# Split gate weights, split pickers and a scatter moved behind the next layer one: a hybrid decoder layer on one core

## The chip, the cores and the metric

One core of a Trainium2 chip runs the whole kernel. The metric is the device time of one execution in microseconds. Times of single instructions come from one profiled execution; its rows use these names: PE is TensorE (PEld its weight loads), DVE is VectorE, ACT is ScalarE, POOL is GpSimd, SP is the engine that issues most DMAs.

## What is computed

One layer of a decoder trunk for 256 tokens of width 1024, all in float32. A normalised input is multiplied by one wide matrix that gives the operands of three branches (an mLSTM, a forgetting attention, a cross-attention to 256 memory tokens) and their gates; the branches are merged into the residual, and a mixture of 32 experts (top 4 of each token) follows.

```python
h = rmsnorm(x, norm_mix); proj = h @ w_in          # q, k, v, 16 gate columns, merge gates, ...
# mLSTM: input gate (4), forget gate (4); forgetting attention: forget gate (8)
...
t = rmsnorm(x, norm_moe)
def expert_step(acc, p):
    w1, b1, w2, b2, ce = p
    u = t @ w1 + b1
    g = jnp.minimum(u[:, :D_FF], SWIGLU_LIMIT)
    lin = jnp.clip(u[:, D_FF:], -SWIGLU_LIMIT, SWIGLU_LIMIT)
    a = g * jax.nn.sigmoid(SWIGLU_ALPHA * g) * (lin + 1)
    return acc + ce[:, None] * (a @ w2 + b2), None
```

## The kernel before

Every engine has a program of its own, and semaphores order them. There are two parts.

**Projections.** The wide products are cut into 32 units of 1024 x 512 weights, each of two slots, 64 slots in all. A slot's weights arrive in a ring of three buffers; ScalarE rounds them to float32r (L555), VectorE subtracts to get the rest (L839), and TensorE runs 48 passes of transposed output (L1226, 256 columns) or 24 of plain output (L1237, 512 columns): high times high, high times low, low times high. Rounding of slot i+2 waits for the end of slot i, as there are two buffers of split weights. A table STAGES, written by hand, hangs the small steps behind slots: behind slot i each engine first drains slot i and splits slot i+2, and then does its part of the steps listed for i. Among them: the convolution and SiLU of mLSTM's q and k in slots 0 to 7, the gate steps (`gate_tokens` behind slot 1, `gates` behind 3, logarithms, sums and columns behind 4, 5 and 7), the heads of mLSTM from slot 12 and of the forgetting attention from slot 24.

The 16 gate columns of each token are computed by `gate_tokens` (L1257) in plain float32, with h as the stationary operand and 16 columns moving, and transposed by `gates` (L1268), so that a gate is a row over tokens. Each head then adds its gate row to a score tile by a matmul with a "picker" (a tile of 12 rows that has -1 in one row): L1304 for the mLSTM, L1330 and L1332 for the attention. A plain float32 matmul is two instructions on TensorE.

**Experts.** The tokens of an expert are gathered into 64 places, so one pass over the 32 experts is enough here. TensorE's program for expert n (L1438): bias product into banks 0 and 1 (L1444); first layer from four weight loads, two halves of columns side by side (L1414, L1415); bias of the second layer into bank 5; gather of expert n+1's tokens (a matmul with a 0/1 selection, bank 2); transposes of the weighted selection (L1467, bank 6); transposes of the activation (L1472, bank 4); second layer from two weight loads (bank 5); transposes of the gathered rows (L1427, bank 3); and the scatter of the result to the tokens (L1487, four products into banks 7, 4, 5, 2). VectorE clamps the two parts of layer one (L1110, L1112), forms the product (L1115, L1119), prepares the selections, copies the gathered rows with their norm weights (L1102, for which the next expert's first product waits) and adds the scattered result to the residual (L1132). ScalarE does the sigmoid (L775) and copies the gathered rows (L770), the selection (L778), the activation (L781) and the second layer's result (L784) out of PSUM.

SP loads six tiles of 2 MiB per expert. First-layer weights have two sets of buffers (odd and even experts), second-layer weights one. For the first AHEAD = 9 pairs the order on SP's queue is: first layer of expert e+1, then second layer of e, each load waiting for its buffer; for the rest it is first and then second layer of the same expert.

Of the kernel before, what the change touches and what calls it, by code (L numbers as in the profile page):

```python
# [29 lines left out]
AHEAD = 9  # L30
CAP = 64
PUT_BANKS = (7, 4, 5, 2)
# [36 lines left out]
_stage(1, "gate_tokens")  # L69
# [3 lines left out]
_stage(7, "gate_columns")  # L73
_stage(19, "mem_turn")
# [14 lines left out]
for _h in range(CA_H):  # L89
# [6 lines left out]
    4: [("x", 0), ("gtok", 0), ("gates", 0)] + [("ml_s", h) for h in range(4)] + [("mem", 0)]  # L96
# [31 lines left out]
def build(nc, x, mem, norm_mix, w_in, b_ml_gates, conv_ml, ml_head_norm, b_fx_gate, norm_mem,  # L128
# [3 lines left out]
    with ctx:  # L132
# [39 lines left out]
        gtok = sb("gtok", [P, TT, 16])  # L172
# [9 lines left out]
        mrun = sb("mrun", [4, S])  # L182
# [58 lines left out]
        ipre = grow[0:4, :]  # L241
        arow = arow_[0:4, :]
# [4 lines left out]
        pick = part("pick", [12, 12, P])  # L247
# [34 lines left out]
        consts = sem("consts")  # L282
# [69 lines left out]
        def _(sp):  # L352
# [102 lines left out]

        @block.gpsimd
        def _(pool):
# [4 lines left out]
            pool.memset(pick[:, :, :], 0.0).then_inc(pool_step, 1)  # L462
            pool.memset(ones[:, :], 1.0).then_inc(consts, 1)
            pool.memset(mval[:, :, :, ML_DV:ML_DV + 1], 1.0).then_inc(consts, 1)
            pool.wait_ge(pool_step, 4)
# [5 lines left out]
            pool.affine_select(out=pick[:, :, :], in_=pick[:, :, :], compare_op=ALU.not_equal, fill=-1.0,  # L471
                               base=0, pattern=[[-1, 12], [0, P]], channel_multiplier=1).then_inc(consts, 1)
            for c in (0, 256):
# [4 lines left out]
                      allow_small_or_imprecise_dtypes=True).then_inc(consts, 1)  # L478
            for h in range(ML_H):
# [32 lines left out]
        ALL_CONSTS = 9  # L512

        @block.scalar
        def _(act):
# [198 lines left out]
            work = dict(conv_silu=conv_silu, gate_logs=gate_logs, gate_columns=gate_columns, mem_turn=mem_turn, ml_turn=ml_turn,  # L714
# [58 lines left out]
            def expert(r, n):  # L773
                act.wait_ge(gate_ready, n + 1)
                act.activation(sig, gate, ACT.Sigmoid, scale=ALPHA).then_inc(sig_ready, 1)  # L775
                keep_gathered(n + r + 2)
                act.wait_ge(selT_done, n + 1)
                act.activation(selWT, bank[6][:, 0:S].rearrange("p (t n) -> p t n", t=TT),  # L778
                               ACT.Copy).then_inc(selWT_ready, 1)
                act.wait_ge(act_turned, n + 1)  # L780
                act.activation(aT, bank[4][:, :].rearrange("p (q h c) -> p q h c", q=4, h=2),  # L781
                               ACT.Copy).then_inc(aT_ready, 1)
# [25 lines left out]
        def _(dve):  # L808
# [96 lines left out]
            def gate_tokens():  # L905
                dve.wait_ge(filled[4], turn(4, ("gtok", 0)))
                dve.tensor_copy(gtok[:, :, :], bank[4][:, 0:16 * TT].rearrange("p (t g) -> p t g", t=TT)).then_inc(drained[4], 1)

            def gates():
                dve.wait_ge(gateb_in, 48)  # L910
                dve.wait_ge(filled[4], turn(4, ("gates", 0)))
                step(dve.tensor_scalar(ipre, bank[4][0:4, S:2 * S], bI[:, 0:1], None, ALU.add))
                dve.tensor_scalar(fpre, bank[4][0:12, 0:S], bF[:, 0:1], None, ALU.add).then_inc(gate_lin, 1)

            def gate_sums():
# [9 lines left out]
                step(dve.tensor_tensor_scan(mrun[:, :], arow[:, :], arow[:, :], 0.0, ALU.max, ALU.max))  # L925

                dve.tensor_tensor(mrow[:, :], mrun[:, :], cF[0:4, :], ALU.add).then_inc(drained[4], 1)
# [90 lines left out]
            work = dict(conv=conv, conv_silu=conv_silu, gate_tokens=gate_tokens, gates=gates, gate_sums=gate_sums, mem_turn=mem_turn,  # L1018
# [88 lines left out]
            def expert(r, m, mg, p):  # L1107
                e, n = m * 2 + p, mg * 2 + p
                dve.wait_ge(gate_done, n + 1)
                dve.tensor_scalar(gate, bank[0][:, :], LIMIT, None, ALU.min).then_inc(gate_ready, 1)  # L1110
                dve.wait_ge(w1_used[p][3], mg + 1)
                dve.tensor_scalar(lin, bank[1][:, :], LIMIT, -LIMIT, ALU.min, ALU.max).then_inc(ffn_step, 1)  # L1112
# [6 lines left out]
                dve.tensor_tensor(act_out.rearrange("c (q p) -> c p q", q=4), lin.rearrange("c (p q) -> c p q", q=4),  # L1119
                                  sig.rearrange("c (p q) -> c p q", q=4), ALU.mult).then_inc(act_ready, 1)  # L1120
# [6 lines left out]
                take_turned(n + r + 2)  # L1127
                for q, b in enumerate(PUT_BANKS):
                    t, half = q // 2, q % 2
                    dst = xs[:, t, 512 * half:512 * (half + 1)]  # L1130
                    dve.wait_ge(put_done, n * 4 + q + 1)
                    dve.tensor_tensor(dst, bank[b][:, :], dst, ALU.add).then_inc(put_added, 1)  # L1132

            def experts(r):
                select(r, 0)
                select_weighted(r, 0)
                pick_expert(0)
                dve.wait_ge(gather_done, r * (NE + 1) + 1)
                select(r, 1)
                take_turned(r * (NE + 1) + 1)  # L1140
                with dve.Fori(0, NE // 2) as m:
                    for p in range(2):
                        expert(r, m, r * (NE // 2) + m, p)

# [4 lines left out]
                dve.wait_ge(put_added, (r + 1) * (4 * NE) + 4)  # L1149
# [18 lines left out]
        def _(pe):  # L1168
# [88 lines left out]
            def gate_tokens():  # L1257
                pe.wait_ge(gatew_in, 48)
                claim(4, ("gtok", 0))
                for t in range(TT):  # L1260
                    for k in range(KT):
                        for part_of_h in (h_hi, h_lo):
                            ins = mm(bank[4][:, 16 * t:16 * (t + 1)], part_of_h[:, k, P * t:P * (t + 1)].bitcast(F32),  # L1263
                                     wg[:, k, :], start=(k == 0 and part_of_h is h_hi),
                                     stop=(k == KT - 1 and part_of_h is h_lo))
                ins.then_inc(filled[4], 1)

            def gates():  # L1268

                claim(4, ("gates", 0))  # L1270
# [251 lines left out]
```

## Time and profile before

| | us |
|---|---|
| median of 3 runs | 1403.13 (1402.58 to 1403.88) |
| profiled execution, in all | 1406.26 |
| its span, first to last instruction | 1404.4 |
| TensorE busy | 1327.1 (94%) |
| VectorE busy | 479.0 (34%) |
| ScalarE busy | 339.6 (24%) |
| weight loads (queue 1) as share of 16 DMA engines | 81.8% |

The share of busy time is a mean over both parts; what a change in one of them is worth has to be read there, from what an engine waits for. A busy TensorE is one whose instructions overlap in the record, so their starts tell more than their durations.

### The profile page before, as it was taken

The page shows a single profiled execution, that of the slowest core. Times are in us where ns is not written, and L with a number is a line of the kernel's source. Part 1 is how long each engine was busy: PE and PEld are TensorE (multiplying, and loading weights), DVE is VectorE, ACT ScalarE, POOL GpSimd, SP SyncE. Part 2 cuts the span into 40 slices and gives each one's busy share as a digit, 9 for nine tenths or more (in the row PEclk, how much of TensorE's full clock was granted, in tenths as well). Part 3 has the DMA queues.
Part 4 walks back from the last instruction along what each step waited for, and adds up shares of the span by engine and source line. Part 5 has one row for each costly group of instructions (what it writes and reads, how often), then busy time and mean ns, then how long its engine had stood idle before and what let it go on. Part 6 is the DMA issues. An engine that isn't in the chain of part 4 may idle for free.

```text
span 1404.4 us, 16020 instructions
## 1 busy us (share of the span) xinstructions
PE 1327.1 (94%) x6471; PEld 689.7 (49%) x6471; DVE 479.0 (34%) x796; ACT 339.6 (24%) x484; POOL 17.2 (1%) x34
## 2 busy tenths in 40 slices
PE   6999999999998999999999999999999999999996
PEld 6989887988886333333333333333333333333332
DVE  4654645445566122222222222232222322222223
ACT  5554554464353110111101111010110101101102
POOL 1000000000101000000000000000000000000000
PEclk9999999999998899999999999999999999999998
DMA  9353433636559699999999999999699999999992
GB/s 306 137 205 140 162 139 120 227 133 247 190 196 394 283 425 427 429 428 428 429 428 428 429 428 429 428 428 429 281 430 426 428 427 428 428 428 429 429 428 92
DMA packets 68224, 474.93 MB, mean 338 GB/s; under 512 B 8480, under 2 KB 10592, under 8 KB 43616
## 3 DMA queue, kind: packets, MB, share of 16 engines
q1 hardware_dynamic: 66048, 473.01, 81.8%
q10 hardware_dynamic: 2144, 1.47, 0.4%
q8 instruction: 23, 0.38, 0.1%
q14 instruction: 9, 0.07, 0.0%
HBM read 473.42 MB, written 1.05 MB: 338 GB/s over the span
## 4 chain that ended last, share of the span: by engine, by line
PE 88%; DVE 7%; ACT 3%; issue 1%; DMA 1%; SPq 0%; DVEq 0%; ACTq 0%
PE bank L1414 48%; PE bank L1237 17%; PE bank L1226 9%; PE bank L1487 4%; DVE big_a L1119 2%; DVE big_a L1115 2%; DVE big_a L1112 2%; PE bank L1444 2%; PE bank L1472 2%; ACT fxqT L781 1%; ACT p_a L784 1%; PE bank L1415 1%; PE bank L1462 1%; PE bank L1263 1%; DMA ring<-in_w_in 1%
## 5 line engine op out<-in xcount | busy, mean ns | idle before, releaser
L1414 PE MATMUL bank<-place,fxqT 128*64 128x512 f32 x1536 | 682.1, 597 | 24.5 <-ACT fxqT L781 24.5
L1415 PE MATMUL bank<-place,fxqT 128*64 128x512 f32 x1536 | 682.3, 597 | 0.0
L1414 PEld LDWEIGHTS bank<-place,fxqT 128*64 128x64 f32 x1536 | 203.0, 137 | 435.0 <-issue 435.0
L1415 PEld LDWEIGHTS bank<-place,fxqT 128*64 128x64 f32 x1536 | 203.0, 137 | 0.0
L839 DVE TENSOR_TENSOR w_lo<-ring,w_hi 128x2048 fp32r<-128x2048 f32 x64 | 146.7, 2292 | 162.5 <-ACT w_hi L555 162.4
L555 ACT ACTIVATE w_hi<-ring 128x2048 fp32r<-128x2048 f32 x64 | 122.8, 1919 | 167.2 <-PE bank L1237 111.0
L1110 DVE TENSOR_SCALAR big_a<-bank 128x512 f32<-128x512 f32 x32 | 22.1, 692 | 383.3 <-PE bank L1415 383.3
L775 ACT ACTIVATE big_a<-big_a 128x512 f32<-128x512 f32 x32 | 20.2, 632 | 504.3 <-DVE big_a L1110 504.3
L1102 DVE TENSOR_TENSOR fxqT<-bank,g_rows 128x256 f32<-128x256 f32 x66 | 24.9, 420 | 267.1 <-PE bank L1427 267.1
L1237 PE MATMUL bank<-w_hi,h_hi 128*128 128x512 f32 x224 | 88.4, 395 | 0.1
L1237 PE MATMUL bank<-w_hi,h_lo 128*128 128x512 f32 x224 | 87.3, 390 | 0.0
L1237 PE MATMUL bank<-w_lo,h_hi 128*128 128x512 f32 x224 | 87.2, 389 | 0.0
L1132 DVE TENSOR_TENSOR xs<-bank,xs 128x512 f32<-128x512 f32 x128 | 79.5, 684 | 17.1 <-PE bank L1487 17.1
L1226 PE MATMUL bank<-h_hi,w_hi 128*128 128x256 f32 x256 | 75.5, 295 | 2.2 <-DVE h_lo L828 2.2
L784 ACT ACTIVATE p_a<-bank 128x512 f32<-128x512 f32 x32 | 19.1, 597 | 232.3 <-PE bank L1415 232.3
L1226 PE MATMUL bank<-h_lo,w_hi 128*128 128x256 f32 x256 | 74.3, 290 | 0.0
L1226 PE MATMUL bank<-h_hi,w_lo 128*128 128x256 f32 x256 | 74.2, 290 | 0.0
L1487 PE MATMUL bank<-p_a,fxqT 64*128 64x512 f32 x256 | 63.6, 611 | 6.3 <-ACT p_a L784 6.3
L1414 PE MATMUL bank<-big_c,sel 128*64 128x512 f32 x132 | 63.8, 607 | 2.5 <-DVE sel L1082 2.5
L1415 PE MATMUL bank<-big_c,sel 128*64 128x512 f32 x132 | 63.8, 607 | 0.0
L1226 PEld LDWEIGHTS bank<-h_hi,w_hi 128*128 128x128 f32 x256 | 51.2, 200 | 3.0 <-DVE w_lo L839 2.6
L1226 PEld LDWEIGHTS bank<-h_lo,w_hi 128*128 128x128 f32 x256 | 51.1, 200 | 0.1
(259 smaller groups left out, 1299.8 us busy)
## 6 DMA issues: line engine op xcount, KB each, us to landing
place<-in_w_exp_in SPq DMA_DIRECT2D x128, 2048.0 KB, 15.2
place<-in_w_exp_out SPq DMA_DIRECT2D x64, 2048.0 KB, 12.4
ring<-in_w_in SPq DMA_DIRECT2D x19, 2048.0 KB, 7.7
ring<-in_w_branch SPq DMA_DIRECT2D x6, 2048.0 KB, 7.8
ring<-in_w_mem_kv SPq DMA_DIRECT2D x4, 2048.0 KB, 8.0
ring<-in_w_out SPq DMA_DIRECT2D x2, 2048.0 KB, 12.5
ring<-in_w_in SPq DMA_DIRECT2D x2, 1024.0 KB, 8.3
xs<-in_x SPq DMA_DIRECT2D x2, 512.0 KB, 4.3
```

The source lines that it names most:

```text
L555: act.activation(hi, whole, ACT.Copy).then_inc(weights_rounded, 1)
L784: act.activation(yS, bank[5][:, :], ACT.Copy).then_inc(yS_ready, 1)
L839: dve.tensor_tensor(lo, whole, hi.bitcast(F32), ALU.subtract).then_inc(weights_split, 1)
L1112: dve.tensor_scalar(lin, bank[1][:, :], LIMIT, -LIMIT, ALU.min, ALU.max).then_inc(ffn_step, 1)
L1115: dve.scalar_tensor_tensor(out=lin, in0=lin, scalar=1.0, in1=gate, op0=ALU.add, op1=ALU.mult).then_inc(ffn_step, 1)
L1119: dve.tensor_tensor(act_out.rearrange("c (q p) -> c p q", q=4), lin.rearrange("c (p q) -> c p q", q=4), sig.rearrange("c (p q) -> c p q", ...
L1132: dve.tensor_tensor(dst, bank[b][:, :], dst, ALU.add).then_inc(put_added, 1)
L1226: ins = mm(bank[i % 4][:, S * c:S * (c + 1)], stationary, moving, start=(k == 0 and n == 0), stop=(k == KT - 1 and n == 2))
L1237: ins = mm(bank[2 * (UNIT_OF[i] % 2) + c][:, :], stationary, moving, start=(k == 0 and n == 0), stop=(k == KT - 1 and n == 2))
L1414: mm(o[0:CAP, :], lhsT, low, start=start, stop=stop)
L1415: return mm(o[CAP:P, :], lhsT, high, start=start, stop=stop)
L1487: mm(bank[b][:, :], selWT[half, t, :], yS[half, :], start=True, stop=True).then_inc(put_done, 1)
```

## The change

- **Gates.** The 16 gate columns are split into a float32r part and the rest like other weights, on ScalarE and VectorE (`gate_weights`, hung behind slot 2), in tiles `o_hi` and `o_lo` that GpSimd clears first. TensorE multiplies them as the stationary operand with h (`gates`, behind slot 3), which gives the gates transposed at once. `gate_tokens` goes, and so do the transposes.
- **Pickers.** The pickers become float32r tiles of 64 rows with -1 in two places; the gate rows are split in two (`gate_rows`, behind slot 8: two copies by ScalarE, two subtractions by VectorE) and lie in rows 0 and 32 on. GpSimd builds the pickers later, and the start no longer waits for them.
- **Scatter.** The scatter of expert n-1's result moves from the end of expert n-1 to expert n, behind its first layer and gather, into banks 7, 3, 0, 1. For expert 0 it scatters zeros, and one more scatter stands behind the loop. TensorE waits for both clamps before it. The transposes of the activation come ahead of those of the selection. VectorE adds the result right behind the activation's product.
- **Clamps.** VectorE's clamps write in the order of the later transposes, so they read PSUM at every fourth element, and the product is straight.
- **Loads.** SP uses the first order of loads for all experts.

```diff
-AHEAD = 9
 CAP = 64
-PUT_BANKS = (7, 4, 5, 2)
+PUT_BANKS = (7, 3, 0, 1)
...
-_stage(1, "gate_tokens")
+_stage(2, "gate_weights")
 _stage(3, "gates")
 _stage(4, "gate_logs")
 _stage(5, "gate_sums")
 _stage(7, "gate_columns")
+_stage(8, "gate_rows")
...
-            with sp.Fori(0, AHEAD) as m:
+            with sp.Fori(0, NE // 2 - 1) as m:
                 for p in range(2):
                     load_w1_after(m + 1, m * 2 + 2 + p, p)
                     load_w2_after(m * 2 + 1 + p, m * 2 + 1 + p)
-            load_w2_after(2 * AHEAD + 1, 2 * AHEAD + 1)
-            with sp.Fori(AHEAD + 1, NE // 2) as m:
-                load_pair(m, m * 2)
+            load_w2_after(NE - 1, NE - 1)
...
+            pool.wait_ge(consts, ALL_CONSTS)
+            pool.memset(o_hi[:, :, 0:P].bitcast(F32), 0.0).then_inc(rows_zero, 1)
+            pool.memset(o_lo[:, :, 0:P].bitcast(F32), 0.0).then_inc(rows_zero, 1)
+            pool.memset(cFs[:, :].bitcast(F32), 0.0).then_inc(rows_zero, 1)
+            pool.memset(mruns[:, :].bitcast(F32), 0.0).then_inc(rows_zero, 1)
+            pool.memset(pick[:, :, :].bitcast(F32), 0.0).then_inc(pick_built, 1)
...
+            def gate_weights():
+                act.wait_ge(gatew_in, 48)
+                act.wait_ge(rows_zero, 4)
+                act.activation(o_hi[:, :, 0:12], wg[:, :, 0:12], ACT.Copy).then_inc(wg_rounded, 1)
+                act.activation(o_hi[:, :, 32:36], wg[:, :, 12:16], ACT.Copy).then_inc(wg_rounded, 1)
+            def gate_rows():
+                act.wait_ge(drained[4], turn(4, ("gates", 0)))
+                act.activation(mruns[0:4, :], mrun, ACT.Copy).then_inc(rows_rounded, 1)
+                act.activation(cFs[0:12, :], cF[:, :], ACT.Copy).then_inc(rows_rounded, 1)
...
+            def gate_weights():
+                for n, (a, b, c) in enumerate(((0, 12, 0), (32, 36, 12))):
+                    dve.wait_ge(wg_rounded, n + 1)
+                    dve.tensor_tensor(o_lo[:, :, a:b], wg[:, :, c:c + b - a], o_hi[:, :, a:b].bitcast(F32),
+                                      ALU.subtract).then_inc(wg_split, 1)
+            def gate_rows():
+                dve.wait_ge(rows_rounded, 1)
+                dve.tensor_tensor(mruns[32:36, :], mrun, mruns[0:4, :].bitcast(F32), ALU.subtract).then_inc(rows_split, 1)
+                dve.wait_ge(rows_rounded, 2)
+                dve.tensor_tensor(cFs[32:44, :], cF[:, :], cFs[0:12, :].bitcast(F32), ALU.subtract).then_inc(rows_split, 1)
...
-                dve.tensor_scalar(gate, bank[0][:, :], LIMIT, None, ALU.min).then_inc(gate_ready, 1)
+                dve.tensor_scalar(gate.rearrange("c (q p) -> c q p", q=4), bank[0][:, :].rearrange("c (p q) -> c q p", q=4),
+                                  LIMIT, None, ALU.min).then_inc(gate_ready, 1)
                 dve.wait_ge(w1_used[p][3], mg + 1)
-                dve.tensor_scalar(lin, bank[1][:, :], LIMIT, -LIMIT, ALU.min, ALU.max).then_inc(ffn_step, 1)
+                dve.tensor_scalar(lin.rearrange("c (q p) -> c q p", q=4), bank[1][:, :].rearrange("c (p q) -> c q p", q=4),
+                                  LIMIT, -LIMIT, ALU.min, ALU.max).then_inc(ffn_step, 1)
...
-                dve.tensor_tensor(act_out.rearrange("c (q p) -> c p q", q=4), lin.rearrange("c (p q) -> c p q", q=4),
-                                  sig.rearrange("c (p q) -> c p q", q=4), ALU.mult).then_inc(act_ready, 1)
+                dve.tensor_tensor(act_out, lin, sig, ALU.mult).then_inc(act_ready, 1)
+                add_put(n + r)
...
-            def gate_tokens():
-                pe.wait_ge(gatew_in, 48)
-                claim(4, ("gtok", 0))
-                for t in range(TT):
-                    for k in range(KT):
-                        for part_of_h in (h_hi, h_lo):
-                            ins = mm(bank[4][:, 16 * t:16 * (t + 1)], part_of_h[:, k, P * t:P * (t + 1)].bitcast(F32),
-                                     wg[:, k, :], start=(k == 0 and part_of_h is h_hi),
-                                     stop=(k == KT - 1 and part_of_h is h_lo))
-                ins.then_inc(filled[4], 1)
             def gates():
+                pe.wait_ge(wg_split, 2)
                 claim(4, ("gates", 0))
-                for t in range(TT):
-                    pe.transpose(bank[4][0:12, P * t:P * (t + 1)], gtok[:, t, 0:12], ident[:, :])
-                    ins = pe.transpose(bank[4][0:4, S + P * t:S + P * (t + 1)], gtok[:, t, 12:16], ident[:, :])
+                for k in range(KT):
+                    passes = [(o_hi[:, k, 0:P], h_hi[:, k, :]), (o_hi[:, k, 0:P], h_lo[:, k, :]),
+                              (o_lo[:, k, 0:P], h_hi[:, k, :])]
+                    for n, (stationary, moving) in enumerate(passes):
+                        ins = mm(bank[4][:, 0:S], stationary, moving, start=(k == 0 and n == 0),
+                                 stop=(k == KT - 1 and n == 2))
...
-                mm(bank[5][:, 0:256], pick[0:4, h, :], mrun[:, :], start=True, stop=True).then_inc(filled[5], 1)
+                mm(bank[5][:, 0:256], pick[:, h, :], mruns[:, :], start=True, stop=True).then_inc(filled[5], 1)
...
-                mm(bank[4][:, 128:384], pick[:, 4 + h, :], cF[:, :], start=False, stop=True).then_inc(filled[4], 1)
+                mm(bank[4][:, 128:384], pick[:, 4 + h, :], cFs[:, :], start=False, stop=True).then_inc(filled[4], 1)
...
+                pe.wait_ge(put_added, (n + r) * 4 + 4)
...
-                        pe.wait_ge(put_added, n * 4 + 4)
+                        pe.wait_ge(yS_ready, n + r + 1)
                         mm(bank[5][:, :], pick_all, b2split[:, :], start=True, stop=False)
+                gather(n * 2 + r * 4 + 4)
+                pe.wait_ge(gate_ready, n + 1)
+                pe.wait_ge(ffn_step, n * 2 + 1)
+                put(n + r)
+                pe.wait_ge(act_ready, n + 1)
+                for q in range(4):
+                    ins = pe.transpose(bank[4][:, P * q:P * (q + 1)], act_out[:, P * q:P * (q + 1)], ident[:, :])
+                ins.then_inc(act_turned, 1)
                 pe.wait_ge(selW_ready, n * 2 + r * 2 + 2)
-                gather(n * 2 + r * 4 + 4)
                 for t in range(TT):
                     ins = pe.transpose(bank[6][:, P * t:P * (t + 1)],
                                        selW[:, t, :, :].rearrange("p o c -> p (o c)"), ident[:, :])
                 ins.then_inc(selT_done, 1)
-                pe.wait_ge(act_ready, n + 1)
-                for q in range(4):
-                    ins = pe.transpose(bank[4][:, P * q:P * (q + 1)], act_out[:, P * q:P * (q + 1)], ident[:, :])
-                ins.then_inc(act_turned, 1)
                 pe.wait_ge(aT_ready, n + 1)
                 for j in range(W2):
                     pe.wait_ge(w2_in[j], n * 16 + 16)
                         ins = both_halves(bank[5], aT[:, k, j, :], w[:, 0:512], w[:, 512:D], False,
                                           j == W2 - 1 and k == 3)
                     ins.then_inc(w2_used[j], 1)
+                pe.wait_ge(put_added, (n + r) * 4 + 6)
                 turn_gathered(n + r + 2)
-                pe.wait_ge(selWT_ready, n + 1)
-                pe.wait_ge(yS_ready, n + 1)
+            def put(k):
+                pe.wait_ge(selWT_ready, k + 1)
+                pe.wait_ge(yS_ready, k + 1)
...
+                put((r + 1) * NE + r)
+                pe.wait_ge(put_added, (r + 1) * (4 * (NE + 1)) + 4)
```

## Rows read from the trace of the kernel before

**Rows 1.** Chain that ended last, from 90 to 200 us: start, us, what.
```profile
95.89 5.75 PE bank L1226 x48
...
190.70 0.41 PE bank L1330 x2
...
191.75 0.62 PE bank L1332 x2
```

**Rows 2.** Timeline of expert 15, VectorE and TensorE: start, us, engine, line, [idle before].
```profile
900.14 0.74 PE L1444 MATMUL bank<-b1split,pick_e 128*128 128x512 f32 x2
...
913.67 0.69 DVE L1110 TENSOR_SCALAR big_a<-bank 128x512 f32<-128x512 f32 x1 [11.83 <-PE bank L1415]
...
915.39 0.69 DVE L1112 TENSOR_SCALAR big_a<-bank 128x512 f32<-128x512 f32 x1 [1.02 <-PE bank L1415]
...
916.99 0.44 PE L1467 MATMUL bank<-ident,selW 128*128 128x128 f32 x2
...
917.95 0.66 PE L1472 MATMUL bank<-ident,big_a 128*128 128x128 f32 x4 [0.53 <-DVE big_a L1119]
...
919.37 0.64 PE L1414 MATMUL bank<-place,fxqT 128*64 128x512 f32 x1 [0.77 <-ACT fxqT L781]
...
926.39 0.66 PE L1427 MATMUL bank<-ident,fxqT 128*128 128x128 f32 x4
...
927.08 0.76 DVE L1102 TENSOR_TENSOR fxqT<-bank,g_rows 128x256 f32<-128x256 f32 x2 [8.30 <-PE bank L1427]
...
927.24 1.99 PE L1487 MATMUL bank<-p_a,fxqT 64*128 64x512 f32 x8 [0.20 <-ACT p_a L784]
...
929.16 0.50 PE L1444 MATMUL bank<-b1split,pick_e 128*128 128x512 f32 x1
```

**Rows 3.** Windows: stretch, length, busy us (instructions) by engine, granted clock, DMA, GB/s.
```profile
36.00:38.00 2.00, 2.00 (x11) 2.00 (x11) 1.09 (x2) 0.00 (x0) 0.00 (x0) 0.50 0.18 29
...
500.00:1000.00 500.00, 474.78 (x2156) 164.94 (x2154) 123.31 (x255) 57.44 (x94) 0.00 (x0) 1.00 1.01 428
1000.00:1030.00 30.00, 28.52 (x133) 9.93 (x131) 7.53 (x16) 2.70 (x5) 0.00 (x0) 1.00 0.64 264
```

**Rows 4.** The page's slices, 40 of 35.1 us each: rate of the DMAs.
```profile
GB/s 306 137 205 140 162 139 120 227 133 247 190 196 394 283 425 427 429 428 428 429 428 428 429 428 429 428 428 429 281 430 426 428 427 428 428 428 429 429 428 92
```

**Rows 5.** Chain that ended last, from 0 to 53 us.
```profile
29.48 8.63 PE bank L1263 x64
38.11 13.16 PE bank L1226 x96
51.27 0.11 PE bank L1272
```

**Rows 6.** Timeline of VectorE from 26 to 56 us.
```profile
28.59 2.29 DVE L839 TENSOR_TENSOR w_lo<-ring,w_hi 128x2048 fp32r<-128x2048 f32 x1 [9.03 <-ACT w_hi L555]
...
34.20 2.29 DVE L839 TENSOR_TENSOR w_lo<-ring,w_hi 128x2048 fp32r<-128x2048 f32 x1
...
38.45 1.42 DVE L821 TENSOR_SCALAR fxv<-fxv,rstd 128x1024 f32<-128x1024 f32 x2
```

**Rows 7.** Timeline of ScalarE from 22 to 50 us.
```profile
29.58 1.92 ACT L555 ACTIVATE w_hi<-ring 128x2048 fp32r<-128x2048 f32 x1 [0.53 <-PE bank L1226]
```

**Rows 8.** Timeline of GpSimd from the start.
```profile
3.63 1.54 POOL L471 TENSOR_SCALAR_AFFINE_SELECT pick<-pick 12x1536 f32<-12x1536 f32 x1
```

**Rows 9.** Instructions grouped by line: busy us, mean ns of one, idle before.
```profile
L1119 DVE TENSOR_TENSOR big_a<-big_a 128x512 f32<-128x512 f32 x32 | 33.7, 1052 | 1.1
...
L770 ACT ACTIVATE fxqT<-bank 128x512 f32<-128x512 f32 x33 | 19.7, 598 | 74.4 <-PE bank L1415 74.4
```

**Rows 10.** Line L368 (loads of second-layer weights) from 984 to 985.5 us.
```profile
L368 SPq DMA_DIRECT2D place<-in_w_exp_out x1: 333/333/333, 984.6 to 984.6; - x1
...
DMA to landing us min/median/max: 17.0/17.0/17.0
```

**Rows 11.** Line L1444 (two bias products open each expert): first and last start.
```profile
L1444 PE MATMUL bank<-b1split,pick_e x64: 388/496/792, 461.9 to 1364.7; 128*128 128x512 f32 x64
```

More of the change, by code:

```diff
@@ L95 @@
 BANK_USERS = {
-    4: [("x", 0), ("gtok", 0), ("gates", 0)] + [("ml_s", h) for h in range(4)] + [("mem", 0)]
+    4: [("x", 0), ("gates", 0)] + [("ml_s", h) for h in range(4)] + [("mem", 0)]
        + [("fx_s", h) for h in range(8)] + [("ml_y", 0)] + [("ca_s", h) for h in range(4)]
@@ L246, in build @@
         vm = big_e[:, 0:2 * D].rearrange("p (t d) -> p t d", t=TT)
-        pick = part("pick", [12, 12, P])
+        pick = part("pick", [64, 12, P], F32R)
+        cFs = part("cFs", [64, S], F32R)
         fxmask = part("fxmask", [P, 384])
@@ L454, in _ @@
             sp.wait_ge(out_sent, 16 * TT)
+        ALL_CONSTS = 8
         @block.gpsimd
@@ L478, in _ @@
                       allow_small_or_imprecise_dtypes=True).then_inc(consts, 1)
+            pool.wait_ge(consts, ALL_CONSTS)
[4 more added lines that the diff above has]
+            pool.memset(pick[:, :, :].bitcast(F32), 0.0).then_inc(pick_built, 1)
+            for n in range(2):
+                pool.wait_ge(pick_built, n + 1)
+                pool.affine_select(out=pick[:, :, :], in_=pick[:, :, :], compare_op=ALU.not_equal, fill=-1.0,
+                                   base=-32 * n, pattern=[[-1, 12], [0, P]], channel_multiplier=1).then_inc(pick_built, 1)
+            pool.wait_ge(pick_built, 3)
             for h in range(ML_H):
@@ L776, in expert @@
                 keep_gathered(n + r + 2)
+                act.wait_ge(act_turned, n + 1)
+                act.activation(aT, bank[4][:, :].rearrange("p (q h c) -> p q h c", q=4, h=2),
+                               ACT.Copy).then_inc(aT_ready, 1)
                 act.wait_ge(selT_done, n + 1)
@@ L911, in gates @@
                 dve.wait_ge(filled[4], turn(4, ("gates", 0)))
-                step(dve.tensor_scalar(ipre, bank[4][0:4, S:2 * S], bI[:, 0:1], None, ALU.add))
+                step(dve.tensor_copy(ipre, bank[4][32:36, 0:S]))
+                step(dve.tensor_scalar(ipre, ipre, bI[:, 0:1], None, ALU.add))
                 dve.tensor_scalar(fpre, bank[4][0:12, 0:S], bF[:, 0:1], None, ALU.add).then_inc(gate_lin, 1)
@@ L923, in gate_sums @@
                 step(dve.tensor_tensor(arow[:, :], ipre, cF[0:4, :], ALU.subtract))
-                step(dve.tensor_tensor_scan(mrun[:, :], arow[:, :], arow[:, :], 0.0, ALU.max, ALU.max))
-                dve.tensor_tensor(mrow[:, :], mrun[:, :], cF[0:4, :], ALU.add).then_inc(drained[4], 1)
+                step(dve.tensor_tensor_scan(mrun, arow[:, :], arow[:, :], 0.0, ALU.max, ALU.max))
+                dve.tensor_tensor(mrow[:, :], mrun, cF[0:4, :], ALU.add).then_inc(drained[4], 1)
             def mem_turn():
@@ L1016, in ca_scores @@
                 normalise(((0, 256), (256, 512)))
-            work = dict(conv=conv, conv_silu=conv_silu, gate_tokens=gate_tokens, gates=gates, gate_sums=gate_sums, mem_turn=mem_turn,
+            work = dict(conv=conv, conv_silu=conv_silu, gate_weights=gate_weights, gate_rows=gate_rows, gates=gates, gate_sums=gate_sums, mem_turn=mem_turn,
                         ml_scores=ml_scores, ml_norm=ml_norm, ml_scale=ml_scale,
@@ L1376, in ca_values @@
                 ins.then_inc(filled[6], 1)
-            work = dict(gate_tokens=gate_tokens, gates=gates, gate_columns=gate_columns, mem_turn=mem_turn, ml_scores=ml_scores,
+            work = dict(gates=gates, gate_columns=gate_columns, mem_turn=mem_turn, ml_scores=ml_scores,
                         ml_values=ml_values, ml_turn=ml_turn, merge_turn=merge_turn, fx_scores=fx_scores, fx_turn=fx_turn,
```

34 lines of the change are left out of this document (15 added, 19 removed).

## The prediction

> **What bounds the kernel now.** I read the chain of work that ended last, then the timeline of one expert, the windows and the page's slices. The run has two parts. In the projections (to about 442 us) the chain runs on TensorE without a hole: one slot of 48 float32r matmuls takes 5.75 us, and small steps sit between the slots [rows 1]. What TensorE no longer does there is saved, as long as the weight splits on ScalarE and VectorE keep up. In the 32 experts two engines are close to each other. TensorE repeats every 29.02 us (900.14 to 929.16 [rows 2]) and is busy 474.78 of 500 us [rows 3]; the holes are waits for VectorE and ScalarE, none is for a load. The DMA engines meanwhile run at share 1.01 and 428 GB/s [rows 3]. An expert brings six loads of 2 MiB, 12.58 MB: at 428 GB/s that is 4.90 us a load and 29.40 us an expert. So the loads are slower than TensorE by 0.38 us an expert and live off a lead. They stop only once: between 1000 and 1030 us the share is 0.64 and the rate 264 GB/s, the dip to 281 of the slices [rows 3, 4], where the order of loads on SP's queue changes: 0.36 x 30 = 10.8 us without loads, which costs nothing today.
>
> **The change, part by part.** The sum is against the profiled span, 1404.4 us; that execution took 1406.26 us in all, 3.1 us above the median 1403.13 us of the runs shown, and I carry the difference over to the median unchanged.
>
> *Gates.* Removed: 64 small matmuls of 8.63 us and four transposes of 0.11 us (51.27 is the first [rows 5]). During them the granted clock falls to 0.50 [rows 3], the 1.2 GHz level, and the next two slots take 13.16 instead of 11.50 us [rows 1, 5], which I take to go with them. Added: 24 matmuls of a slot's shape, half a slot, 2.9 us. On TensorE alone this gives 8.63 + 0.43 + 1.66 - 2.9 = 7.8 us. But the 8.63 us were also cover. Slot 2 needs the split that VectorE ends at 28.59 + 2.29 = 30.88 [rows 6]; slot 1 ends at 29.48, so TensorE waits 1.4 us. Slots 2 and 3 then run from 30.9 to 42.4. The new gates step waits for the split gate weights, which VectorE makes last of slot 2's work: ScalarE's rounding of 1.92 us behind slot 2, which ends at 36.7 (it starts 0.1 us behind a slot's end, as at 29.58 [rows 7]), the weight split of 2.29 us, the convolution of 3.3 us (30.88 to 34.20 [rows 6]), two small subtractions (0.5, an estimate). 38.75 + 2.29 + 3.35 + 0.5 = 44.9. VectorE's earlier work is done by 38.8: the scaling of the memory rows, 1.42 us [rows 6], moves up to 37.1. TensorE waits 2.5 us, runs the gates to 47.8 and starts slot 4 there instead of at 51.7: **3.9 us** are left of 7.8. Between the ends 0.5 (the clock falls in this wait and costs 3.3 us, twice what it cost above) and 6.4 (no second wait) I take 3.9, which follows VectorE's queue. The small steps that ScalarE and VectorE get at slot 8 lie beside a slot in which TensorE is the late one. GpSimd's clearing of tiles ends well before 39 us, when ScalarE first needs it; if it held VectorE up at the start, that might cost the 1.54 us of one of its larger instructions [rows 8], kept for the range.
>
> *Pickers.* Four float32 ones of the long size and eight heads with 0.41 + 0.62 us [rows 1] become one float32r pass each. By the slot's rate (5.75 / 48) a pass of 256 columns is 0.12 us; a switch of formats may add 0.1. With 0.15 for the shorter and 0.17 for the longer: 4 x 0.45 + 8 x 0.71 = 7.5 us; ends 5.5 and 8.5. I take **7.2**, as the first head's softmax has little room before its transposes (0.3, an estimate). Gates and pickers move the experts forward by 11.1 us.
>
> *The scatter.* Today the selection's transposes start at 916.99, right behind the gather, those of the activation wait 0.53 us for VectorE until 917.95, and the second layer starts at 919.37, 1.42 us later [rows 2]. The scatter, 1.92 us (927.24 to 929.16 [rows 2]), now stands behind the gather: 916.99 + 1.92 + 1.42 = 920.33. That adds 0.96 us; the rest fills the wait of 0.53 and takes the place of the selection's transposes, which move under ScalarE's copy. At the expert's end it disappears, with its own wait of 0.20. But there it covered VectorE's copy of the gathered rows (927.08 + 0.76 = 927.84 [rows 2]), for which the next expert's first matmul waits: that now starts at 927.9 instead of 929.16. Saved 1.26, added 0.96: **0.30 us an expert**, period 28.72. Queued behind the new wait on TensorE (for the two clamped tiles, as the scatter now uses their banks) is the activation's path; the second clamp ends at 915.39 + 0.69 = 916.08 [rows 2], 0.9 us before it is needed. VectorE's four additions now run under the second layer.
>
> *The clamps.* They now read PSUM at every fourth element and write in order; the product, which took 1052 ns with a scattered write [rows 9], becomes a straight one. A scattered read of PSUM by VectorE is not in the trace. Bounds: nothing (ScalarE's copy L770 reads PSUM just so, at 598 ns for 512 columns [rows 9]) or the 0.36 us by which L1119 exceeds a clamp. Up to 0.9 us each is covered, so I take nothing. The Trainium skill, Vector Engine (DVE) Microarchitecture Reference, section Measured stream behaviour on trn2, says that a port keeps its rate only on runs of at least two adjacent words, and gives up to 2.5 ns a column for short steps; for 512 columns that would be some 0.75 us more (an estimate from that page), still under the cover. L1119's write agrees with it, ScalarE's read doesn't show it.
>
> *The loads.* All experts now use the earlier order, so the hole of 10.8 us goes and the stream is unbroken. The load issued at 984.6 (second half of the second-layer weights, expert 18, counted from 0) lands 17.0 us later, at 1001.6 [rows 10]; expert 30's is 72 loads on, 1001.6 + 72 x 4.90 = 1354.4. Expert 15 starts at 900.14, since the last one starts 16 periods later [rows 2, 11]; TensorE reaches this load today at 900.14 + 15 x 29.02 + 22.7 = 1358.1 (22.7: half of the second layer behind 919.37, up to 926.39 [rows 2]). With thirty periods 0.30 shorter and 0.96 later inside the expert it would be there at 1350.1: **the loads become the bound** near expert 24 and hold TensorE to 1354.4. So the loop gives 3.7 us and not 8 to 9; expert 31, whose loads come early, gives another 0.3.
>
> *The end.* A last scatter stands behind the loop and waits for the copy of gathered rows: 927.9 instead of 927.24, **0.65 us** later.
>
> Sum: 3.9 + 7.2 + 3.7 + 0.3 - 0.65 = 14.5 us. Span 1389.9; **1388.6 us** against the median.
>
> **The rivals.**
> *The rate of the loads.* As they now end the chain, 1% is 8.9 us. The slices within the loop read 425 to 430 GB/s apart from the dip [rows 4]. 425 makes a load 4.934 us; over the 180 loads of the unbroken stream this is 6 us later, 1395. At 430 it is 4 us earlier, TensorE is nearly alone in charge, 1384.5. The trace's 428 over 500 us decides for me. Chance 0.17 for the two ends together. The Trainium skill, DMA: Bandwidth & Descriptors, section Measured, has 425 GB/s for a long load; by its figure the sum would be 1395 too.
> *The clock falls in the early wait, or a wait in the loop eats its 0.30 us.* The projections give 0.5 + 7.2, or the loop nothing: 1392 to 1393. For it: the clock fell once at that very place. Against it: the wait is 2.5 us, with dense matmuls on both sides. Chance 0.15.
> *Slower than before: the clamps.* If each takes 1.95 us, the second ends at 913.67 + 2 x 1.95 + 0.05 = 917.6 [rows 2], 0.63 us behind the scatter's turn; 31 x (0.63 - 0.30) + 0.65 uses up the 11.1 us, and each 0.1 us beyond costs 6 us more: at 2.2 us some 1418. It decides from 1.95 us, nearly twice the slowest row of this size. Chance 0.05.
> *The change doesn't do what it says* (no faster picker pass, gates as long as before): only the loop's 3.4 us, 1399.8. The slots' float32r matmuls speak against it. Chance 0.03.
>
> **How the numbers follow.** My case, 1388.6 with 1385 to 1393 of its own, has 0.60. The range takes in the load rates and the early clock: 1382 to 1396. About 0.2% (2.8 us) is what a measurement of this kernel can tell from no change. Faster 0.91, within it 0.03, slower 0.06: the clamps, and a little for what I have not seen.
>
> **What would show it.** Right: slot 4 starts near 47.8 with two waits before it (a weight split, the gate weights) and no clock of 0.50 there; pickers of 0.1 to 0.2 us; the first expert starts near 450.8 instead of 461.9 [rows 11]; periods of 28.7 us that turn into 29.4 in the last quarter, with TensorE waiting for second-layer weights; no dip in the DMA row; a wait of about 0.9 us for the gathered rows at every expert's start. Wrong: clamps over 1.5 us with the scatter waiting for them, periods of 29.0 or more from the start, or a rate of loads away from 428 GB/s.

## The result and the profile after

| | before | after |
|---|---|---|
| median | 1403.13 us (7 runs, 1401.68 to 1405.51) | 1396.9 us (7 runs, 1394.62 to 1399.47) |
| profiled execution, in all | 1406.26 | 1396.59 |
| its span | 1404.4 | 1394.8 |
| first bias product of the experts [rows 11] | 461.9 | 454.7 |
| last bias product of the experts | 1364.7 | 1353.3 |

The ratio is 0.9951, with a 95% interval of 0.9941 to 0.996: 0.5% faster, 6.2 us. The prediction was 1388.6 us with a range of 1382 to 1396: **wrong**. The sign and the loop's mechanism came out; the price of the pickers, the clock at the start and the offset carried over to the median did not.

The page of the changed kernel, from the granted clock to the DMA rows; the dip that the slices of before had [rows 4] is gone, and the stream now ends early:

```profile
PEclk9999999999998999999999999999999999999998
...
GB/s 308 154 203 127 181 125 150 209 121 264 181 237 380 313 422 428 427 428 429 427 428 428 428 428 428 428 427 429 428 427 429 428 428 428 428 427 428 429 374 31
```

The chain that ended last, from 1150 to 1340 us (start, us, what): from expert 24 on it consists of second-layer loads and TensorE's work between them.

```profile
1145.71 25.51 DMA place<-in_w_exp_out
...
1175.20 25.44 DMA place<-in_w_exp_out
1204.51 25.55 DMA place<-in_w_exp_out
...
1322.19 25.53 DMA place<-in_w_exp_out
```

Before, the same stretch of the chain holds no load; its longest pieces are the scatter and VectorE's product:

```profile
1159.35 1.99 PE bank L1487 x8
...
1265.00 1.07 DVE big_a L1119
```

Behind the first expert, successive starts of L1482 (L1444 before) are 28.77 to 28.78 us apart, from expert 24 on 29.37 to 29.42; before, 29.00 to 29.02 throughout. The waits of TensorE (engine, line, for whom: us in total, times, longest):

```profile
PE bank L1482 <- DVE fxqT L1134: 29.6, 32, 0.9
PE bank L1450 <- ACT fxqT L801: 17.5, 32, 0.5
...
PE bank L1267 <- DVE w_lo L862: 3.2, 1, 3.2
PE bank L1450 <- DMA place<-in_w_exp_out: 2.9, 7, 0.4
...
PE bank L1306 <- DVE o_lo L931: 2.3, 1, 2.3
```

The early part, chain of the changed kernel from 14 to 56 us; it answers to [rows 5]:

```profile
13.17 9.88 DMA fxv<-in_mem
...
23.14 2.20 ACT fxkT L539 x4
...
25.88 1.58 ACT w_hi L565
...
27.49 2.30 DVE w_lo L862
...
29.84 8.63 PE bank L1267 x48
...
46.10 0.37 DVE o_lo L931 x2
...
46.52 3.14 PE bank L1306 x24
49.66 6.37 PE bank L1278 x28
```

Slot 4 starts at 49.66, 2.0 us earlier than before (51.70 [rows 5]). ScalarE's rounding of slot 2 stands behind its square sums of the memory rows, which wait for a DMA that lands at 23.05; so VectorE's split ends at 29.79. TensorE has been without work since about 26.6 (the wait of 3.2 us above), and slot 2 runs at half clock, 8.63 us for 48 instead of 5.75. The window (stretch, length, busy us by engine, granted clock, DMA share, GB/s) and a head of the forgetting attention (chain, 187 to 205 us), which answers to [rows 1]:

```profile
28.94:35.77 6.83, 5.93 (x28) 5.93 (x28) 6.69 (x11) 3.20 (x4) 0.00 (x0) 0.50 0.83 263
```

```profile
187.23 0.22 PE bank L1365 x2
187.45 0.26 PE bank L1366
187.71 0.63 PE bank L1367 x2
188.33 0.31 PE bank L1368
188.64 5.94 PE bank L1267 x48
```

The picker passes of 0.41 and 0.62 us are now 0.26 and 0.31: half of each, not the 0.15 and 0.17 of the prediction. The same chain before, beside [rows 1], has the neighbours with 128 rows: L1329 and L1346 are pairs of float32 passes of 128 and of 256 columns.

```profile
190.48 0.22 PE bank L1329 x2
...
191.12 0.63 PE bank L1331 x2
...
192.37 5.94 PE bank L1226 x48
198.31 0.43 PE bank L1346 x2
```

Against before, the slot starts give 2.1 us at slot 5 (gates), 4.5 more by slot 32 (1.0 for the mLSTM's four, 3.5 for the eight heads), 0.6 more at the first expert, 3.3 in the loop, and 0.9 back at the end: 9.6 us between the two spans.

Of the 3.3 us in the loop, some 1.5 stand in the first expert alone, which takes 30.47 us instead of 32.02. The granted clock differs there (the window of the first expert before, then after; the clock is the third number from the end):

```profile
461.90:493.90 32.00, 30.51 (x125) 10.31 (x125) 5.53 (x13) 2.70 (x5) 0.00 (x0) 0.90 0.75 311
```

```profile
454.70:485.20 30.50, 29.00 (x125) 9.88 (x125) 6.98 (x15) 2.70 (x5) 0.00 (x0) 0.94 0.77 317
```

Two runs below that have the old loop (the front alone, the padding alone) also take 30.7 us for the first expert, so about 1.3 us of this goes with the clock there (0.94 in both) and not with the change of the loop.

### The profile page after: what moved, and what is told of

It is laid out like the page before. It is cut to its first block, busy times and chain, and to the rows that moved or that the text cites. A ratio compares the mean times of both kernels' runs of the same rounds, so it can differ in the third digit from the quotient of the medians.

```text
span 1394.8 us, 16000 instructions
## 1 busy us (share of the span) xinstructions
PE 1309.4 (94%) x6415; PEld 677.2 (49%) x6415; DVE 477.0 (34%) x806; ACT 340.4 (24%) x488; POOL 21.4 (2%) x39
## 4 chain that ended last, share of the span: by engine, by line
PE 79%; DMA 14%; DVE 3%; ACT 2%; issue 1%; SPq 1%; DVEq 0%; ACTq 0%
PE bank L1450 42%; PE bank L1278 17%; DMA place<-in_w_exp_out 13%; PE bank L1267 7%; PE bank L1533 4%; PE bank L1482 1%; DVE fxqT L1134 1%; PE bank L1463 1%; ACT fxqT L801 1%; PE bank L1507 1%; PE bank L1451 1%; PE bank L1499 1%; DMA fxv<-in_mem 1%; PE bank L1391 0%; PE bank L1410 0%
## 5 line engine op out<-in xcount | busy, mean ns | idle before, releaser
L1142 DVE TENSOR_SCALAR big_a<-bank 128x512 f32<-128x512 f32 x32 | 22.1, 692 | 438.6 <-PE bank L1451 438.6
L1482 PE MATMUL bank<-b1split,pick_e 128*128 128x512 f32 x64 | 23.2, 444 | 29.6 <-DVE fxqT L1134 29.6
```

What stands on the lines that cost most here:

```text
L1142: dve.tensor_scalar(gate.rearrange("c (q p) -> c q p", q=4), bank[0][:, :].rearrange("c (p q) -> c q p", q=4), LIMIT, None, ALU.min).then_ ...
L1482: mm(bank[part_][:, :], pick_all, b1split[:, 512 * part_:512 * (part_ + 1)], start=True, stop=False)
```

## The experiments

Each run is compared with runs of before on the same chip (medians 1403.82, 1404.12 and 1404.43 in the three groups). The changed kernel itself, timed once more in the third group:

> The changed kernel, once more, for the times beside the two runs above and for a second profiled execution. Theory (the granted clock falls for 3.4 or 6.8 us behind the early wait, by the execution): the first expert starts at 453.5 or at 454.7 us, and the median is 1395 to 1398 us again. Rival (the differences of 3 to 5 us between the changed kernel and the runs of earlier calls came from the chip): a median at or below 1394 us.

Measured: 1397.16 us, ratio 0.9946 (0.9932 to 0.996); its first expert started at 456.2. The chip does not explain the differences below. The half-rate stretches of this execution were 30.5 to 33.9 and 47.6 to 51.0 us, other than in the first: the clock's part of the early loss varies from execution to execution. Four executions with the same front (these two, the old load order and the bias first) start their first expert at 453.5 to 456.2, so the forecast of 453.5 or 454.7 was too narrow.

**Pickers: is it the rows?**

```diff
-        mruns = sb("mruns", [64, S], F32R)
+        mruns = sb("mruns", [P, S], F32R)
-        pick = part("pick", [64, 12, P], F32R)
-        cFs = part("cFs", [64, S], F32R)
+        pick = part("pick", [P, 12, P], F32R)
+        cFs = part("cFs", [P, S], F32R)
```

> The changed kernel with pickers and gate rows of 128 rows instead of 64 (the added ones are zero), so that the lone float32r passes have the same shape of weights as their neighbours. Theory A (a lone pass of another format pays about 0.3 us whatever its rows): pickers still 0.25 and 0.31 us, time within 0.5 us of the changed kernel. Theory B (it is the change from 128 to 64 rows and back that costs): pickers fall to 0.12 to 0.2 us, 20 of them give 1.5 to 3 us, 1394 to 1395.5 us.

Measured: 1391.19 us, ratio 0.9908 (0.9893 to 0.9924), some 6 us better than the changed kernel (each against the runs of before on its chip). The chain of the same head:

```profile
187.84 0.22 PE bank L1365 x2
188.06 0.06 PE bank L1366
188.12 0.48 PE bank L1367 x2
188.60 0.12 PE bank L1368
188.72 5.75 PE bank L1267 x48
```

Theory B, and more than it said: each picker pass loses 0.19 to 0.20 us, and so do the neighbours with full rows, L1367 (0.63 to 0.48) and the next slot (5.94 to 5.75). So the price sits at a change of the number of rows, in either direction: four changes a head, 0.73 us. The weight loads show how. First the changed kernel (TensorE's weight loads: start, us, line, tile, rows and columns), then this one:

```profile
188.26 0.18 PEld L1368 LDWEIGHTS bank<-cFs,pick 64*128 64x128 f32 x1 [0.33 <-issue]
188.57 0.19 PEld L1267 LDWEIGHTS bank<-o_hi,w_hi 128*128 128x128 f32 x1
```

```profile
188.23 0.19 PEld L1368 LDWEIGHTS bank<-cFs,pick 128*128 128x128 f32 x1
188.44 0.19 PEld L1267 LDWEIGHTS bank<-o_hi,w_hi 128*128 128x128 f32 x1
188.56 0.19 PEld L1267 LDWEIGHTS bank<-o_lo,w_hi 128*128 128x128 f32 x1
```

With 64 rows the slot's first weight load starts at 188.57, together with its matmul; with 128 rows it runs ahead (188.44, its matmul 188.56). At a change of rows the load isn't hidden. The Trainium skill, TensorEngine Tiling (Array Packing), section Key Properties, says that changing the tiling mode drains TensorE. If a weight tile of 64 rows counts as another mode than one of 128, these rows agree, at 0.15 to 0.20 us a change.

Then before itself, with nothing but this (float32 pickers, mrun and cF padded with zero rows):

```diff
-        mrun = sb("mrun", [4, S])
+        mrun = sb("mrun", [P, S])
-        pick = part("pick", [12, 12, P])
+        pick = part("pick", [P, 12, P])
-        cF = part("cF", [12, S])
+        cF = part("cF", [P, S])
...
-                mm(bank[5][:, 0:256], pick[0:4, h, :], mrun[:, :], start=True, stop=True).then_inc(filled[5], 1)
+                mm(bank[5][:, 0:256], pick[:, h, :], mrun[:, :], start=True, stop=True).then_inc(filled[5], 1)
```

> The kernel before, with nothing of the change; only its pickers, of 4 and 12 rows in plain float32, and the gate rows are padded with zero rows to 128. Theory (what the pickers cost is mostly the change of the number of rows from 128 to fewer and back, not the number of passes): a head of the forgetting attention takes 0.06 + 0.12 us twice instead of 0.41 + 0.62, and its neighbours lose 0.3; 8 heads give 8 us and four of the mLSTM 2, 8 to 10 us faster than before, more than the change's split. Rival (the plain float32 format between float32r passes costs it): still 0.41 + 0.62, within 0.5 us of before.

Measured: 1398.07 us, ratio 0.9955 (0.9941 to 0.9968): padding alone gives as much as the whole change. Some 1.3 us of it in the profiled execution are the first expert's (30.71 us instead of 32.02), where the clock differs; the heads are the larger part. A head in its chain:

```profile
189.85 0.22 PE bank L1331 x2
190.07 0.22 PE bank L1332 x2
190.29 0.43 PE bank L1333 x2
190.73 0.43 PE bank L1334 x2
191.16 5.75 PE bank L1228 x48
```

L1332 and L1334 (L1330 and L1332 in [rows 1], 0.41 and 0.62) lose 0.19 each, and their neighbours as much (the slot behind them took 5.94 in before): about 0.77 a head by the slot starts. My 8 to 10 us were too much, since the two float32 passes take 0.22 and 0.43, not the time of float32r ones; that difference is what the split is worth at 128 rows.

**The start: what idles TensorE, and the clock**

```diff
-_stage(2, "gate_weights")
+_stage(1, "gate_weights")
```

> The changed kernel with the split of the gate weights hung behind slot 1 instead of slot 2. Theory (the second early wait, about 0.4 us at present because the clock has made slots 2 and 3 late, stands on VectorE's order, and it shows again as 2.5 us where the clock holds): the wait before the gates goes, but slot 2's weight split comes no earlier, so slot 4 starts 0 to 1 us earlier than at 49.7 us; 1396 to 1397 us. Rival (the gate weights in front of slot 3's splitting delay slot 3): slot 3 late by 0.5 to 1 us, no gain.

Measured: 1394.59 us, ratio 0.9927 (0.9914 to 0.9941). The gates wait no longer: 96 matmuls run from 29.76 to 43.04 and the gates follow at once; slot 4 starts at 45.9. I had expected at most 1 us; it is 3.7, of which 2.3 are the wait, and the rest is a half-rate stretch of 3.4 us instead of 6.8. The first wait stands. The next run takes it away too:

```diff
-            act.wait_ge(scaled, 2)
-            square_sums(mems, 1, [mem_in, mem_in])
...
                 drain(i)
+                if i == 0:
+                    act.wait_ge(scaled, 2)
+                    square_sums(mems, 1, [mem_in, mem_in])
```

> As the run before, and ScalarE's square sums of the memory rows, which wait for a DMA that lands at 23 us, moved behind the rounding of slot 2. Theory (TensorE's 3.2 us without work from 26.6 to 29.8 us come from that wait in front of the rounding of slot 2, and the clock of 0.50 from 28.9 to 35.8 us comes from TensorE's wait): slot 2 starts at 26.7 to 28 us, the clock stays at 1.00, slot 4 starts near 41 to 44 us instead of 49.7; 5 to 8 us earlier, of which the loads' floor in the loop keeps less than it would without it. Rival (the clock falls whatever is in front of it): slot 4 at 46 to 47 us, 3 us. Rival (the memory tokens' normalisation, now later, delays something else): no gain or a loss.

Measured: 1389.08 us, ratio 0.9889 (0.9874 to 0.9904). The chain from 14 to 46 us, and a window of it:

```profile
14.51 23.40 PE bank L1268 x192
37.91 2.88 PE bank L1307 x24
40.79 5.24 PE bank L1279 x23
```

```profile
26.00:42.00 16.00, 16.00 (x130) 15.76 (x129) 14.27 (x23) 9.94 (x11) 0.00 (x0) 1.00 0.91 316
```

Slots 0 to 3 without a hole, the clock at 1.00 (2.4 GHz), slot 4 at 40.8 instead of 49.7: the theory. Removing both waits removed the fall of the clock; the kernel with four edits, further down, has neither wait at the slots and no stretch at 0.50 before 425 us either. Every other run with the changed front had a stretch at 0.50 between 28.9 and 51.7 us, but not behind every wait: with the front alone the wait at slot 2 was 2.4 us, the clock stayed at 1.00 up to 46.5 us, and it fell only behind the second wait, of 2.3 us. The loads kept nothing of this gain, against what I expected: the first expert starts 6.9 us earlier than in the changed kernel (447.8) and the last one 7.4 (1345.9), as the stream of loads starts earlier too (its first tight group of loads is issued from 403.5 us on instead of 412.3).

**The loop and its loads.** The two halves of the change by themselves:

> The kernel before with the loop's part of the change alone (scatter behind the next first layer, clamps in the transposes' order, load order), gates and pickers old. Theory (an unbroken stream of loads at 4.90 us each is the floor of the late experts): periods of 28.8 us that turn into 29.4 near expert 24, the loop gives 3 to 4 us and the end takes about 0.9 back, so 2 to 3.5 us faster than before. Rival (TensorE bounds the loop throughout): 0.25 us from each of 32 experts, 8 us faster. Rival (the loop's part is worth nothing): within 0.5 us of before.

> The kernel before with the gates and pickers of the change alone, old loop and old load order. In the changed kernel's trace this part moved the experts forward by 7.2 us. Theory (before's loop is bound by TensorE and its loads have a lead): all of it is kept, 6.5 to 7.5 us faster than before, and with the loop's part (2 to 3.5) more than the whole change measured (6.2), because the loads, whose start is given by the last load buffers' release, bind sooner when the experts start sooner. Rival (the parts simply add): 6.2 less what the loop alone gives, about 3 to 4 us.

Measured: the loop alone 1401.17 us, ratio 0.9978 (0.9969 to 0.9987), 2.7 us; periods of 28.78 that turn into 29.35 at expert 27. The front alone 1397.72 us, ratio 0.9961 (0.9947 to 0.9975), 6.1 us, a little under the 6.5 to 7.5 of the theory; the interval, 3.5 to 7.4 us, touches the rival's 3 to 4. By the intervals their sum, 8.8, can't be told from the whole change (6.2 and 7.3). Now the load order undone:

```diff
-            with sp.Fori(0, NE // 2 - 1) as m:
+            with sp.Fori(0, AHEAD) as m:
                 for p in range(2):
                     load_w1_after(m + 1, m * 2 + 2 + p, p)
                     load_w2_after(m * 2 + 1 + p, m * 2 + 1 + p)
-            load_w2_after(NE - 1, NE - 1)
+            load_w2_after(2 * AHEAD + 1, 2 * AHEAD + 1)
+            with sp.Fori(AHEAD + 1, NE // 2) as m:
+                load_pair(m, m * 2)
```

> The changed kernel with the load order of the kernel before (18 experts in the first order, then first and second layer of the same expert). Theory (the loads are the floor of the late experts): the hole in the stream, 10.8 us, comes back and TensorE is late by up to as much less what lead is left at the end of the loop (0.4 us): 5 to 10 us slower than the changed kernel, 1402 to 1407 us. Rival (the loads don't bound): no difference, 1397 us.

Measured: **1392.24 us**, ratio 0.9919 (0.9905 to 0.9932). Neither: the old order is faster by 4 to 5 us, although the hole in the stream is back in part (340 GB/s in one slice; share 0.69 over the 20 us from 990 us, so 6.2 us without loads instead of 10.8). Its periods stay at 28.78 to the last expert, and TensorE waits for no load. Two loads of the changed kernel show why (lines of the loads on SP's queue; the last line is from issue to landing), first-layer weights for expert 31 and, issued 13 us later, the second half of the second layer of expert 30:

```profile
L364 SPq DMA_DIRECT2D place<-in_w_exp_in x1: 333/333/333, 1309.5 to 1309.5; - x1
...
DMA to landing us min/median/max: 28.5/28.5/28.5
```

```profile
L370 SPq DMA_DIRECT2D place<-in_w_exp_out x1: 333/333/333, 1322.2 to 1322.2; - x1
...
DMA to landing us min/median/max: 25.5/25.5/25.5
```

The first lands at 1338.0 and isn't used before 1364.5; the second lands at 1347.7, and TensorE takes it at 1347.8. The order of the change puts four first-layer loads (19.6 us), needed an expert later, ahead of the two that are needed at once. The old order turns this round at expert 19. It costs the hole of 6.2 us once and brings the urgent loads forward by 19.6. With it the load that answers to the second one,

```profile
L371 SPq DMA_DIRECT2D place<-in_w_exp_out x1: 333/333/333, 1317.2 to 1317.2; - x1
...
DMA to landing us min/median/max: 16.2/16.2/16.2
```

lands at 1333.4, 8.8 us ahead of its use at 1342.2. My theory read a hole in a queue as loss, when it paid for a better order.

That loads, and not TensorE, bound the late experts of the changed kernel was tested by making TensorE faster:

```diff
-                pe.wait_ge(gotT_ready, n * 2 + r * 2 + 2)
                 pe.wait_ge(put_added, (n + r) * 4 + 4)
                 for part_ in range(2):
                     mm(bank[part_][:, :], pick_all, b1split[:, 512 * part_:512 * (part_ + 1)], start=True, stop=False)
+                pe.wait_ge(gotT_ready, n * 2 + r * 2 + 2)
```

> The changed kernel with the wait for the copied rows moved behind the two bias products, which don't need them; TensorE loses up to 0.5 us an expert of the 0.9 us that it waits there. Theory (the loads are the floor): the early periods fall to 28.3 us, the turn to 29.4 comes earlier (near expert 14 to 18 instead of 24), and the time is within 1 us of the changed kernel's, 1396 to 1397.5 us. Rival (TensorE bounds the loop): 0.5 us in each of 32 experts, 14 to 18 us faster, 1380 us.

Measured: 1394.38 us, ratio 0.9933 (0.992 to 0.9947). Periods of 28.05 to 28.12, from expert 13 on 29.42, and TensorE's longest wait in the loop is now for the loads:

```profile
PE bank L1450 <- DMA place<-in_w_exp_out: 20.9, 19, 1.2
```

0.7 us of TensorE in each expert, 22 in all, bought 2 to 3, of which 1.2 stand already at the first expert's start (453.5): the stream in this order is the floor.

**Together.** Four of the edits in one kernel (old load order, bias first, 128 rows, splits first):

> The changed kernel with four edits of the earlier runs together: the old load order, the wait for copied rows behind the bias products, pickers of 128 rows, the weight splits first in the projections. Theory (the load order of the changed kernel fetches first-layer weights 30 us ahead of their use and in front of second-layer weights that are needed at once; with the old order the loads have a lead of 7 to 12 us to the end): the front gives 11 us (7 for the splits, 4.5 for the pickers), periods stay at 28.1 us until the last quarter at least and then turn into 29.4, and the end comes 15 to 25 us earlier on top: 1360 to 1370 us. Rival (a stream of 184 loads at 4.90 us is a floor that no order moves): the loop can't shrink, only the order's own 5 us and part of the front remain, 1382 to 1388 us.

Measured: **1367.82 us**, ratio 0.9738 (0.9725 to 0.9752), 2.6% faster than before. Periods of 28.1, 29.4 from expert 13 to 18 (the loads bound there, in the order of the change), then 28.1 again behind the turn of the order and 29.4 in the last expert but one. The forecast of the time held; that of 28.1 until the last quarter did not. The first bias product starts at 441.7 us, the last at 1325.1.

**The profiled execution of before.**

> The kernel before, once more, for a second profiled execution. Theory (the 3.1 us by which its first profiled execution lay above the median was that execution's alone): this one lies within 1.5 us of the median, 1403.1 us, and the difference stands in the times at which the granted clock is 0.50, not in single instructions. Rival (profiling itself costs this kernel 3 us): 1406 us again.

Measured: its profiled execution took 1405.21 us, 1.5 above the median of 1403.75. Other kernels' profiled executions lie from 1.6 below to 1.9 above their medians, so the 3.1 of the first one were not a constant. The stretches at 0.50 are as long in both executions of before (6.8 and 20.5 us); that they make the difference isn't shown.

## Why the prediction was wrong

The miss is 8.3 us: 4.9 in the span (1389.9 forecast, 1394.8 measured), and 3.4 because I carried over the 3.1 us by which the profiled execution of before lay above its median; that of after lies 0.3 below its own. The 4.9 us are 1.8 for the gates, 2.7 for the pickers, 0.7 for the loop and 0.25 for the end, less 0.6 that came unforeseen at the first expert. The points:

- **Gates, 3.9 forecast, 2.1 measured (0.8 in the changed kernel's second execution): wrong in the clock.** Both waits came, at slot 2 and before the gates. I took no fall of the clock into the sum, as the waits would be short with dense work on both sides; the one at slot 2 was 3.2 us instead of 1.4, since slot 1 ended earlier than I reckoned (26.6 instead of 29.5 us; the clock was up from 15.3 instead of 21.0 us) while the split hung on the landing of the memory rows. Half rate took 2.9 us of slot 2. That was the rival "the clock falls in the early wait", at 0.15; the run with the splits first, which has neither wait, shows that the waits were its cause. Which of them the clock falls behind, and for how long, differs between runs.
- **Pickers, 7.2 forecast, 4.5 measured: wrong, the largest miss among the terms of the sum.** "By the slot's rate a pass of 256 columns is 0.12 us; a switch of formats may add 0.1": the slot's rate holds where every pass has 128 rows (0.12 measured with padding), and what was added was not of the format but of the rows. The 0.41 and 0.62 of [rows 1] held the price already: the pairs with 128 rows in the same chain, L1329 and L1346, take 0.22 and 0.43, 0.19 less each. I read the two values as the price of two passes.
- **The scatter, 0.30 us an expert, period 28.72: right**, measured 28.78. The wait of 0.9 us for the copied rows came as forecast.
- **The clamps: nothing, right.** L1142 and L1145 take 692 ns against 0.69 us in order [rows 2]. The Trainium skill's figure (Vector Engine (DVE) Microarchitecture Reference, section Measured stream behaviour on trn2) would have added some 0.75 us (an estimate); it is measured on tiles in SBUF, and this read of PSUM shows none of it.
- **The loads bind near expert 24: right.** The sum also took for granted that the stream of loads comes earlier by as much as the experts, and it did: the load reckoned for 1354.4 landed at 1347.7, with the experts 7.2 us earlier. The size of the loop's gain (3.7 and 0.3 forecast, 3.3 measured, and 0.6 at the first expert's start besides) agrees in part by luck, as about 1.3 of it is the clock's in the first expert. And I named the hole's disappearance without its cost: before, TensorE waited for no load, and at 28.78 us a period the new order is a loss of 4 to 5 us against the old one.
- **The end, 0.65 forecast, 0.9 measured: right.**
- **Rate of the loads: right**, 428 GB/s; the measured time lies near that rival's 1395, but came about in another way.

The range ended at 1396, because the clock and the pickers' end of 5.5 stood in it one at a time and the offset not at all; the result has all three, with the pickers below their end.

## What to carry to other kernels

Pad a lone matmul whose weights have fewer rows than its neighbours' with zeros to their number (grouping by rows wasn't tried): here such a pass cost 0.19 to 0.20 us and its neighbour 0.15 to 0.20, and fewer passes didn't remove that. Where a queue of loads is the floor, compare each landing with its use: the order is wrong where one load waits 26 us in a buffer while the next is late, and a hole may be the price of a better order. A profiled execution's distance from the median is no term of a sum but a width of the range: here it went from 1.6 us below to 3.1 above.

## What was not expected of the hardware

A change between 128 and 64 (or 12, or 4) rows of weights costs 0.15 to 0.20 us on either side, seen in 128-row neighbours too. VectorE reads PSUM at every fourth element at full speed, 692 ns for 512 columns. Whether the scatter's products of 64 rows in the loop pay the same price wasn't tried.
